# Listing the second round's rows by themselves in a routed expert layer, and choosing tiles 5 and 6's experts before tile 6's row passes

## The chip, the cores and the metric

One core of one Trainium2 chip runs the whole layer as a single program. The metric is the device time in microseconds (us), smaller is better. Engines are named as in the profile: PE is TensorE, DVE VectorE, ACT ScalarE, POOL GpSimd, SP SyncE, which issues most transfers.

## The reference

One decoder layer on 1024 tokens of width 1024: a joint projection, three mixers (RWKV-7, RG-LRU, stick-breaking attention), an output projection with a residual and layer norm, then a mixture of 16 experts, of which each token takes two out of one group of four, and a second layer norm. The part around the change:

```python
x = layer_norm(ALPHA * x + mix, ln1_g, ln1_b)
scores = softmax(x2d @ router_w + router_b)            # 16 experts in 4 groups
sel = argmax(sum of the two best of each group)        # one group
top_vals, top_idx = lax.top_k(cand, 2)                 # two experts in it
gates = top_vals / jnp.sum(top_vals, -1, keepdims=True)
# assignments sorted by expert, padded to blocks; per block:
h  = jax.nn.silu(xb @ w_gate[e]) * (xb @ w_up[e])
yb = (h @ w_down[e]) * g[:, None]
acc = acc.at[tok].add(yb)
x = layer_norm(ALPHA * x + moe, ln2_g, ln2_b)
```

## The kernel before

Tokens lie in 8 tiles of 128 rows (`NT = 8`). After the mixers PE multiplies tile after tile by the output weights (`out_pe`; a tile has two halves of eight contraction steps, each step is two matmul records in the profile). DVE adds the residual and takes the moments (`out_residual`), ACT normalises (`out_norm_act`), DVE applies the norm's gain and bias to the whole tile (`out_gain`, `out_bias`, one pass of 1024 columns each). The router's logits come from small products made beside this (`logits_dve`). `choose` picks group and experts for a run of tiles: first tiles 0 to 4, then 5 and 6 (turn 2), then 7 (turn 3); in it DVE subtracts the maximum, ACT takes exponentials (`router_act`), and some twenty short DVE steps follow.

The expert stage runs in rounds of 128 assignments, 19 in this input, about 23 us each. A round gathers its rows from memory (POOL, an indirect transfer into `Xg`), PE transposes them (`xg_transposes`), multiplies by gate and up weights, transposes the hidden values (`hidden_transposes`), and multiplies by the down weights (`down_products`, two halves of four steps); DVE and ACT scale by the gate (`gated`), POOL scatters the rows into the sums. In a round PE already transposes the next round's rows between its own products.

Round 0 is filled early, from tiles 0 to 6 alone (`EARLY = 7`), with rows of the first expert: `early_places_pe` and `early_rows_dve` number and mark them, `early_tokens_pe` and `early_tokens_dve` turn the marks into row numbers (`block_tok[:, 0:1]`). 22 idle matmuls (`keep_clock`) stand between the last tile and round 0. All other assignments get their place when tile 7 has chosen: `router_dve` works out a place for each of the 16 x 128 assignments (two per token), marks it with its round (`in_col`, `col_hot`, 33 columns each) and its row in the round (`row_hot`, 128 columns each), `tokens_pe` sums the marks to the row numbers of all rounds, `block_tokens_dve` writes them, and `gates_dve`, `gates_pe`, `block_gates_dve` do the same for the gates. These products stand by hand between round 0's own (`first_expert_pe`). Nothing reorders: each engine runs its instructions in the written order and waits on semaphores; `step` makes DVE wait for its own last instruction. SP's queue holds the weight loads; `s_gates` at 2 lets the loads from the third expert on start.

## Time and profile before

| | us |
|---|---|
| three runs | 1221.96, 1223.3, 1224.83 |
| median | 1223.3 |
| the profiled execution | 1224.56 |
| its span, first to last instruction | 1222.8 |
| PE busy in the span | 1172.9 (96%) |
| DVE busy | 525.7 (43%) |
| ACT busy | 342.7 (28%) |
| POOL busy | 167.4 (14%) |

Times in the rows are counted from the start of the span. PE's share is high all along, so the shares alone don't say what a change in one place is worth; the place is read from the timelines, where a bracket behind a row gives the idle time ahead of it and what ended it.

### The profile page before, as it was taken

How to read it: one execution, taken by the hardware profiler on the slowest of the kernel's cores; microseconds unless marked ns; L12 is line 12 of the kernel's file. 1: busy time of each engine (PE TensorE's matmuls, PEld its weight loads, DVE VectorE, ACT ScalarE, POOL GpSimd, SP SyncE). 2: the span in 40 equal slices, each digit the busy share in tenths (PEclk: the TensorE clock that was granted, in tenths of full speed). 3: DMA queues.
4: the chain of work that ended last, by engine and by line, in shares of the span. 5: the costliest groups of instructions: out<-in, count | busy, mean ns of one | idle time of the engine just before them, and what ended most of it. 6: DMA issues, size and time to landing. Idle time of an engine off the chain costs nothing.

```text
span 1222.8 us, 26865 instructions
## 1 busy us (share of the span) xinstructions
PE 1172.9 (96%) x11263; PEld 558.1 (46%) x11263; DVE 525.7 (43%) x983; ACT 342.7 (28%) x546; POOL 167.4 (14%) x222
## 2 busy tenths in 40 slices
PE   7999999999989999999899999899999999999995
PEld 3444444444557776777544444333333333333331
DVE  7166532144538777777335456711111111111147
ACT  1044312333335556555532112000010000000044
POOL 4122400000012221121000001011011011011021
PEclk9999999999999999999999999899999999999998
DMA  5111101110000100100270862699779948998566
GB/s 224 52 50 35 37 34 52 35 35 18 0 2 4 38 3 3 38 4 3 71 293 1 329 241 103 238 364 386 286 232 330 332 124 295 348 321 292 172 189 225
DMA packets 63067, 178.40 MB, mean 146 GB/s; under 512 B 3296, under 2 KB 3424, under 8 KB 62960
## 3 DMA queue, kind: packets, MB, share of 16 engines
q1 hardware_dynamic: 56560, 153.70, 34.3%
q0 software_dynamic: 6400, 23.11, 7.3%
q8 instruction: 87, 1.43, 0.5%
q14 instruction: 20, 0.16, 0.0%
HBM read 152.68 MB, written 24.12 MB: 145 GB/s over the span
## 4 chain that ended last, share of the span: by engine, by line
PE 85%; DVE 6%; ACT 3%; issue 3%; DMA 3%; POOL 0%; POOLq 0%; DVEq 0%; SPq 0%; ACTq 0%
PE PS L2202 29%; PE PS L249 10%; PE PS L361 8%; PE PS L1480 8%; PE PS L370 3%; PE PS L822 3%; PE PS L347 3%; PE PS L1157 2%; PE PS L841 2%; PE PS L1166 2%; PE PS L1176 2%; DMA YT<-x1d,RK 2%; PE PS L2182 2%; PE PS L506 1%; PE PS L897 1%
## 5 line engine op out<-in xcount | busy, mean ns | idle before, releaser
L2202 PE MATMUL PS<-ALL,YT 128*32 128x512 f32 (+1 forms) x3648 | 401.7, 596 | 6.3 <-issue 4.6
L2202 PEld LDWEIGHTS PS<-ALL,YT 128*32 128x32 f32 x3648 | 127.8, 110 | 264.5 <-issue 263.6
L1480 PE MATMUL PS<-SQ,YT 128*128 128x512 f32 x256 | 114.3, 596 | 0.6 <-issue 0.6
L2390 DVE TENSOR_TENSOR YT<-YT,PS 128x256 f32<-128x256 f32 x38 | 14.3, 417 | 226.1 <-PE PS L2202 226.1
L361 PE MATMUL PS<-XS 128*128 128x512 f32 x224 | 97.4, 593 | 0.0
L1480 PEld LDWEIGHTS PS<-SQ,YT 128*128 128x128 f32 x256 | 47.7, 190 | 58.9 <-issue 57.8
L361 PEld LDWEIGHTS PS<-XS 128*128 128x128 f32 x224 | 42.3, 190 | 54.4 <-issue 53.9
L2156 POOL DMA_INDIRECT sums<-YT,RK x18 | 29.1, 1617 | 237.0 <-DVE YT L2410 237.0
L2410 DVE TENSOR_SCALAR YT<-PS,RK 128x512 f32<-128x512 f32 x18 | 13.5, 750 | 106.1 <-PE PS L2202 106.1
L822 PE MATMUL PS<-XS 64*64 64x64 f32 x1920 | 48.0, 227 | 7.9 <-ACT XS L979 6.8
L822 PEld LDWEIGHTS PS<-XS 64*64 64x64 f32 x1920 | 37.1, 134 | 25.2 <-ACT XS L979 12.5
L2341 ACT COPY YT<-PS 128x256 f32<-128x256 f32 x19 | 7.1, 372 | 141.8 <-PE PS L2229 141.8
L773 POOL COPY XS<-ident 128x384 f32<-128x384 f32 x16 | 11.4, 737 | 247.7 <-PE PS L370 195.5
L2336 ACT ACTIVATE YT<-PS 128x512 f32<-128x512 f32 x19 | 11.4, 598 | 119.5 <-PE PS L2202 119.5
L1189 ACT COPY XS<-PS 128x512 f32<-128x512 f32 (+3 forms) x72 | 35.0, 487 | 31.8 <-PE PS L1166 31.3
L2350 ACT ACTIVATE YT<-PS,RK 128x512 f32<-128x512 f32 x18 | 12.4, 688 | 110.9 <-PE PS L2202 110.9
L249 PE MATMUL PS<-XS 128*128 128x512 f32 x96 | 43.3, 593 | 0.0
L249 PE MATMUL PS<-SQ,YT 128*128 128x512 f32 x96 | 43.3, 593 | 0.0
L249 PE MATMUL PS<-SQ,XS 128*128 128x512 f32 x96 | 43.2, 592 | 0.0
L1227 DVE TENSOR_TENSOR_SCAN TT<-XS,begin 128x127 f32<-128x127 f32 (+3 forms) x48 | 39.2, 832 | 8.7 <-ACT XS L1209 8.4
L370 PE MATMUL PS<-XS 128*128 128x384 f32 x128 | 41.6, 486 | 0.0
L1166 PE MATMUL PS<-ident,XS 128*128 128x128 f32 x216 | 39.0, 289 | 0.9 <-DVE XS L1246 0.5
(474 smaller groups left out, 1629.1 us busy)
## 6 DMA issues: line engine op xcount, KB each, us to landing
ALL<-in_w_gate SPq DMA_DIRECT2D x16, 2048.0 KB, 13.7
ALL<-in_w_upx SPq DMA_DIRECT2D x16, 2048.0 KB, 12.4
ALL<-in_w_down SPq DMA_DIRECT2D x16, 2048.0 KB, 20.1
XS<-in_w_in SPq DMA_DIRECT2D x21, 512.0 KB, 3.6
XS<-in_xT SPq DMA_DIRECT2D x16, 512.0 KB, 10.8
x1d<-RK SPq DMA_DIRECT2D x9, 512.0 KB, 10.1
SQ<-in_w_out SPq DMA_DIRECT2D x8, 512.0 KB, 4.4
RK<-in_x SPq DMA_DIRECT2D x8, 512.0 KB, 6.6
```

The lines of the kernel that those rows point to most:

```text
L249: m = e.matmul(quarter(p, i), left[:, k * P:(k + 1) * P], right[:, k, :], start=k == 0, stop=k == 3)
L347: m = e.matmul(PS[n][:, half * HB:(half + 1) * HB], XS[:, 8 + n, kt * P:(kt + 1) * P], XS[:, kt, half * HB:(half + 1) * HB], start=kt == 0 ...
L361: m = e.matmul(acc[:, half * HB:(half + 1) * HB], XS[:, 8 + n % 4, kt * P:(kt + 1) * P], XS[:, kt, half * HB:(half + 1) * HB], start=kt == ...
L370: m = e.matmul(acc[:, 0:SBA_W], XS[:, kt, i * P:(i + 1) * P], wv[:, kt, :], start=kt == 0, stop=kt == KT - 1)
L822: ins = e.matmul(acc[to, 3 * n * C:(3 * n + 1) * C], left, right, start=True, stop=True)
L841: ins = e.matmul(block64(RB(2 * (lv % 2)), q, n), block64(M1, q, n), block64(U_, q, n), start=True, stop=True)
L1166: ins = e.transpose(PS[1][:, k * P:(k + 1) * P], E2[u % 2][:, hh, k * P:(k + 1) * P], ident[:, :])
L1189: e.copy(AT2[u % 2][:, hh, 0:w], PS[1][:, 0:w]).then_inc(s_bt, 1)
L1227: e.tensor_tensor_scan(R[:, 0:w - 1][:, ::-1], keep[:, 1:w][:, ::-1], begin[:, HB - w + 1:HB][:, ::-1], 0.0, ALU.mult, ALU.max).then_inc(s ...
L1480: ins = e.matmul(PS[i % 2][:, half * HB:(half + 1) * HB], YT[:, kt, i * P:(i + 1) * P], WO[kt][:, half * HB:(half + 1) * HB], start=kt == ...
L2156: e.indirect_dma_start(sums, bass.IndirectOffsetOnAxis(put_tok, 0), Yb, None, compute_op=ALU.add)\
L2202: ins = e.matmul(acc[r, :], rows[:, r], right, start=start, stop=stop)
```

## The change

Four things are moved or split. The choice for tiles 5 and 6 goes ahead of tile 6's gain and bias: the gain now stands inside `choose`, the bias behind it. PE's last half tile is cut at other steps around `early_places_pe` and `early_tokens_pe`, and the early masks and two steps of the gates (`top_gates`, split off `gates_of_chosen`) move ahead of the early row numbers. A new product, `next_tokens_pe`, sums the marks of the rows alone for round 1: an assignment whose row number within round 1 is not between 0 and 127 matches no column; `next_tokens_dve` writes these 128 row numbers. The marks for all rounds (`marks_dve`) and their product (`tokens_pe`) come later in round 0, behind them the gates. Rows of marks are made by one wide instruction instead of 7 or 8 of 128 columns, from integers instead of bf16.

```diff
 after_delta_pe
-            out_pe(e, 7, [1], OUT_KT[:6])
+            out_pe(e, 7, [1], OUT_KT[:2])
             early_places_pe(e)
-            out_pe(e, 7, [1], OUT_KT[6:7])
+            out_pe(e, 7, [1], OUT_KT[2:5])
             early_tokens_pe(e)
-            out_pe(e, 7, [1], OUT_KT[7:])
+            out_pe(e, 7, [1], OUT_KT[5:])
 after_delta_dve
-                out_gain(e, i)
-                out_bias(e, i)
+                if i < EARLY - 1:
+                    out_gain(e, i)
+                    out_bias(e, i)
             choose(e, 5, EARLY, 2)
+            out_bias(e, EARLY - 1)
             early_rows_dve(e)
+            top_gates(e, 0, EARLY)
             early_tokens_dve(e)
...
-            early_masks_dve(e)
 choose
-            if turn == 3:
-                out_gain(e, NT - 1)
+            if turn > 1:
+                out_gain(e, b - 1)
             e.wait_ge(s_qa, turn)
 early_rows_dve (the masks were early_masks_dve)
-            for i in range(EARLY):
-                ins = e.tensor_scalar(early_hot[:, i * P:(i + 1) * P], row_iota, early_at[:, i:i + 1], None, ALU.is_equal)
-            ins.then_inc(s_qd, 1)
+            TTo(early_hot.rearrange("p (i c) -> p i c", c=P), under(row_iota, EARLY), over(early_at, P), ALU.is_equal)\
+                .then_inc(s_qd, 1)
+            step(e, e.tensor_single_scalar(early_not, early_at, P, ALU.is_ge))
+            step(e, TTo(te(am)[:, 0:EARLY, TURN[0]], te(am)[:, 0:EARLY, TURN[0]], early_not, ALU.mult))
+            ahead(e, s_hd, s_hd2, s_yd, s_htd)
 router_dve
+            go(e.scalar_tensor_tensor(place_r, at_base, -float(P), at_diff, ALU.add, ALU.add))
             step(e, TTo(place_i, at_base, at_diff, ALU.add))
...
+            nh = next_hot.rearrange("p (k c) -> p k c", c=P)
+            for k in range(2):
+                TTo(nh[:, k * NT:(k + 1) * NT, :], under(row_iota, NT), over(place_r[:, k * NT:(k + 1) * NT], P),
+                    ALU.is_equal).then_inc(s_hot, 1)
...
+        def next_tokens_dve(e):
+            wait(e, s_idp, 1)
+            step(e, e.tensor_copy(place_f[:, 1:2], next_sum[:, 0:1]))
...
+            e.scalar_tensor_tensor(block_tok[:, 1:2], place_f[:, 1:2], -1.0, empty[:, 1:2], ALU.add, ALU.add).then_inc(s_idx, 1)
...
+        def next_tokens_pe(e):
+            for n in range(2 * NT):
+                if n % NT == 0:
+                    e.wait_ge(s_hot, n // NT + 1)
+                ins = e.matmul(next_sum, next_hot[:, n * P:(n + 1) * P], next_of[:, n % NT, :], start=n == 0,
+                               stop=n == 2 * NT - 1)
+            ins.then_inc(s_idp, 1)
 moe_pool, scatter
+                e.wait_ge(s_idx, 3)
 first_expert_pe
                 up_products(e, slots[1])
-                tokens_pe(e)
+                next_tokens_pe(e)
                 hidden_transposes(e, i, 0)
...
                     xg_transposes(e, half)
+                tokens_pe(e)
+                down_products(e, i, slots[2], 1, range(2, FT - 1))
                 gates_pe(e)
...
-                down_products(e, i, slots[2], 1, range(2, FT))
+                down_products(e, i, slots[2], 1, range(FT - 1, FT))
 moe_dve, round 0
+            next_tokens_dve(e)
             hidden(0)
+            first_gates_dve(e)
+            hidden_turned(0)
+            marks_dve(e)
+            gate_of(0)
+            rows_turned(0)
             block_tokens_dve(e)
-            hidden_turned(0)
+            top_gates(e, EARLY, NT)
             step(e, gates_of_chosen(e, EARLY, NT))
             gates_dve(e)
-            gate_of(0)
-            rows_turned(0)
-            block_gates_dve(e)
             e.wait_ge(s_ys, 16)
             gated(0, Yb)
+            block_gates_dve(e)
```

What stands in a row on DVE where tile 6's choice ends, before (the last two steps of the choice, the early masks' input, places and marks, the first row-number step) and then now; L1393 is tile 6's bias, L1883 and L1884 are the masks, L1837 and L1838 `top_gates`:

```order
L1824 TENSOR_TENSOR RK<-RK 128x32 x2
L1870 TENSOR_SCALAR RK<-RK 128x7
L1872 TENSOR_TENSOR RK<-PS,RK 128x7
L1874 TENSOR_SCALAR YT<-RK 128x128 x7
L1879 COPY RK<-PS 128x1
```

```order
L1829 TENSOR_TENSOR RK<-RK 128x32 x2
L1393 TENSOR_TENSOR RK<-RK,TT 128x1024
L1878 TENSOR_SCALAR RK<-RK 128x7
L1880 TENSOR_TENSOR RK<-PS,RK 128x7
L1881 TENSOR_TENSOR YT<-RK 128x896
L1883 TENSOR_SCALAR RK<-RK 128x7
L1884 TENSOR_TENSOR RK<-RK 128x7
L1837 TENSOR_TENSOR RK<-RK 128x2x28
L1838 TENSOR_REDUCE RK<-RK 128x2x7
L1889 COPY RK<-PS 128x1
```

The bias pass came in ahead of the marks, and masks and gate sums came in between the marks and the row numbers.

PE in round 0 from the list's product to the end of the round, before and then now; L2028 and L2056 are `tokens_pe`, L2048 is `next_tokens_pe`, L2182 and L2211 transpose round 1's rows, L2035 and L2063 are the gates, L2202 and L2231 expert products:

```order
L2028 MATMUL PS<-YT 128x66 x16
L2220 REGISTER_ALU
L2223 MATMUL PS<-ident,YT 128x128 x2
L2229 MATMUL PS<-ident,YT 128x128 x2
L2202 MATMUL PS<-ALL,YT 32x512 x24
L2268 REGISTER_ALU
L2182 MATMUL PS<-ident,YT 128x128 x8
L2035 MATMUL PS<-YT 128x99 x16
L2273 TENSOR_LOAD RK
L2202 MATMUL PS<-ALL,YT 32x512 x8
```

```order
L2048 MATMUL PS<-RK,YT 128x2 x16
L2249 REGISTER_ALU
L2252 MATMUL PS<-ident,YT 128x128 x2
L2258 MATMUL PS<-ident,YT 128x128 x2
L2231 MATMUL PS<-ALL,YT 32x512 x24
L2297 REGISTER_ALU
L2211 MATMUL PS<-ident,YT 128x128 x8
L2056 MATMUL PS<-YT 128x66 x16
L2231 MATMUL PS<-ALL,YT 32x512 x4
L2063 MATMUL PS<-YT 128x99 x16
L2304 TENSOR_LOAD RK
L2231 MATMUL PS<-ALL,YT 32x512 x4
```

The wide list moved behind the transposes, with the gates' product one down step behind it.

DVE in the same round, from the gates of tile 7 to the copy of the turned rows (L2400) before, and from that copy (L2431) on now; L1970 to L1974 and L1990 to L1994 split the gates in three, L1976 and L1996 are the gate marks, L1982 to L1985 of now the row numbers of all rounds:

```order
L1836 RECIPROCAL RK<-RK 128x1
L1837 SCALAR_TENSOR_TENSOR RK<-RK 128x2
L1970 CAST YT<-RK 128x16
L1971 TENSOR_TENSOR RK<-RK,YT 128x16
L1972 CAST YT<-RK 128x16
L1973 TENSOR_TENSOR RK<-RK,YT 128x16
L1974 CAST YT<-RK 128x16
L1976 TENSOR_TENSOR YT<-YT 128x16x33 x3
L2405 COPY RK<-RK 128x1
L2400 COPY YT<-PS 128x512
```

```order
L2431 COPY YT<-PS 128x512
L1982 COPY RK<-PS 128x31
L1983 TENSOR_SCALAR RK<-RK 128x31
L1984 SCALAR_TENSOR_TENSOR RK<-PS,RK 128x31
L1985 SCALAR_TENSOR_TENSOR RK<-RK 128x31
L1837 TENSOR_TENSOR RK<-RK 128x2x4
L1838 TENSOR_REDUCE RK<-RK 128x2
L1843 TENSOR_TENSOR RK<-RK 128x1
L1844 RECIPROCAL RK<-RK 128x1
L1845 SCALAR_TENSOR_TENSOR RK<-RK 128x2
L1990 CAST YT<-RK 128x16
L1991 TENSOR_TENSOR RK<-RK,YT 128x16
```

Now the copy of the turned rows stands ahead of tile 7's gates; two casts, one subtraction and the three gate marks follow the last row.

## Rows read from the trace of the kernel before

**Rows 1.** The page's chain of waits, shares of the span by engine.

```profile
PE 85%; DVE 6%; ACT 3%; issue 3%; DMA 3%; POOL 0%; POOLq 0%; DVEq 0%; SPq 0%; ACTq 0%
```

**Rows 2.** PE by lines, 794.33 to 1186 us: busy us, mean ns, idle before, releaser.

```profile
L2202 PE MATMUL PS<-ALL,YT 128*32 x3272 | 357.7, 593 | 5.3 <-issue 4.6
```

**Rows 3.** PE's timeline, tile 7 to round 0: start us, us, what, idle before.

```profile
719.43 32.86 PE L1480 MATMUL PS<-SQ,YT 128*128 128x512 f32 x76
752.53 0.18 PE L1994 MATMUL PS<-RK 128*128 128x7 bf16 x1 [0.24 <-DVE RK L1822]
...
754.55 0.31 PE L2003 MATMUL PS<-YT 128*128 128x2 bf16 x7 [0.72 <-DVE YT L1874]
...
755.67 4.91 PE L808 MATMUL PS<-restart,identb 128*128 128x512 bf16 x22
760.76 1.09 PE L2182 MATMUL PS<-ident,YT 128*128 128x128 f32 x8 [0.18 <-DMA YT<-x1d,RK]
762.29 4.50 PE L2202 MATMUL PS<-ALL,YT 128*32 128x512 f32 x40 [0.44 <-ACT YT L2329]
```

**Rows 4.** PE's timeline, round 0 from the up products to round 1.

```profile
767.47 9.65 PE L2202 MATMUL PS<-ALL,YT 128*32 128x512 f32 x88
778.15 0.43 PE L2028 MATMUL PS<-YT 128*128 128x66 bf16 x8 [1.03 <-DVE YT L1952]
779.46 0.43 PE L2028 MATMUL PS<-YT 128*128 128x66 bf16 x8 [0.87 <-DVE YT L1952]
...
781.82 8.03 PE L2202 MATMUL PS<-ALL,YT 128*32 128x512 f32 x48 [0.64 <-DVE YT L2396]
789.78 1.09 PE L2182 MATMUL PS<-ident,YT 128*128 128x128 f32 x8
790.71 0.91 PE L2035 MATMUL PS<-YT 128*128 128x99 bf16 x16
791.55 1.92 PE L2202 MATMUL PS<-ALL,YT 128*32 128x512 f32 x16
794.33 6.21 PE L2202 MATMUL PS<-ALL,YT 128*32 x56 [0.86 <-issue]
```

**Rows 5.** Stretches: length, busy of PE, PEld, DVE, ACT, POOL; granted clock; DMA.

```profile
583.00:585.80 2.80, 1.29 (x25) 0.85 (x17) 0.69 (x1) 2.77 (x5) 0.00 (x0) 1.00 0.00 0
586.00:589.20 3.20, 3.20 (x20) 1.12 (x22) 0.00 (x0) 0.24 (x1) 0.00 (x0) 0.50 0.00 0
592.80:594.20 1.40, 0.08 (x2) 0.00 (x0) 0.00 (x0) 1.37 (x3) 0.00 (x0) 1.00 0.00 0
777.20:780.40 3.20, 1.09 (x18) 0.81 (x18) 3.17 (x20) 0.00 (x0) 0.00 (x0) 1.00 0.14 54
780.50:787.20 6.70, 6.06 (x31) 1.89 (x34) 4.74 (x20) 0.37 (x1) 1.58 (x3) 0.50 0.23 73
```

**Rows 6.** DVE's timeline: tile 6's gain and bias, its choice, the early marks.

```profile
745.31 1.23 DVE L1388 TENSOR_TENSOR RK<-RK,SQ 128x1024 f32<-128x1024 f32 x1 [0.76 <-ACT RK L1412]
746.57 1.22 DVE L1393 TENSOR_TENSOR RK<-RK,TT 128x1024 f32<-128x1024 f32 x1
...
748.41 0.18 DVE L1792 TENSOR_TENSOR RK<-RK 128x16 f32<-128x16 f32 x1 [0.30 <-ACT RK L1989]
...
753.17 1.23 DVE L1874 TENSOR_SCALAR YT<-RK 128x128 bf16<-128x128 bf16 x7
```

**Rows 7.** DVE's timeline in round 0: marks, row numbers, gates, gate marks.

```profile
776.71 2.69 DVE L1952 TENSOR_SCALAR YT<-RK 128x128 bf16<-128x128 bf16 x16
...
780.43 0.18 DVE L1962 COPY RK<-PS 128x32 f32<-128x32 f32 x1
...
781.59 0.16 DVE L1833 TENSOR_TENSOR RK<-RK 128x8 f32<-128x8 f32 x1
...
783.61 2.01 DVE L1976 TENSOR_TENSOR YT<-YT 128x528 bf16<-128x528 bf16 x3
```

**Rows 8.** POOL's timeline: the gathers of round 0 and of round 1.

```profile
756.32 1.11 POOL L2134 DMA_INDIRECT YT<-x1d,RK  x1 [0.29 <-POOL RK L2132]
...
783.65 1.01 POOL L2147 DMA_INDIRECT YT<-x1d,RK  x1 [0.79 <-POOL RK L2144]
```

## What I predicted, before the changed kernel had run

> **What bounds the kernel now.** I read the chain of waits first: TensorE (PE) carries 85% of it [rows 1]. From 794.33 us to the end of the expert rounds PE runs through, with 5.3 us idle in 3272 matmul records, 4.6 of them loop turns [rows 2]. So any time by which the second round starts earlier or later than 794.33 is handed on to the end, and the question is only when that round starts. I therefore read PE's own timeline from the last output tile to 794.33 [rows 3, 4]: each bracket there is time in which PE stood. It stands 0.24 and 0.72 us in tile 7, 0.18 and 0.44 before round 0, then 1.03, 0.87 and (after two transposes) 0.64 in the middle of round 0. Third, the granted clock by stretches [rows 5]: it is 1.00 (2.4 GHz) up to 780.4 and 0.50 (1.2 GHz) from 780.5 to 787.2, after 3.2 us in which PE was busy for 1.09. The price is in rows 4: 48 down-product matmuls took 8.03 us, where 88 took 9.65 us before (0.11 each, so 5.28 for 48): 2.75 us. Around 781 there are thus nearly 5 us to be had: waits and lost clock. Last, VectorE (DVE) over the same time, as it is what PE waits for [rows 6, 7].
>
> **Part 1: the choice ahead of tile 6's row passes.** Before, gain and bias (1.23 and 1.22) stand ahead of the choice, and the first step that needs the exponentials is at 748.41 [rows 6]. Now two short steps go ahead while ScalarE still normalises tile 6, the gain fills the wait for the exponentials, and that step follows the gain directly, at about 746.5: 1.9 us earlier. PE, though, now stops for the choice after two of the eight contraction steps of its last half tile instead of six. By 32.86 us for 76 matmuls [rows 3] one takes 0.43; eight fewer end at 752.29 - 3.44 = 748.85. The choice comes to PE at 752.53 - 1.9 = 750.65. So PE stands 1.8 us, where it stood 0.24 + 0.72 = 0.96. The second of those goes: the bias (1.22) now lies between choice and early marks, so the marks start near 753.17 - 1.9 + 1.22 - 0.1 = 752.4, take about 1.07 as one instruction of 896 (1.22 x 896/1024) and end at 753.45, when PE has done its next three steps (six matmuls, 2.6 us). Net: the tile ends 0.65-0.8 us later; I take 0.65.
> Here a rule speaks against the change. The row shows seven 128-column marks in 1.23 us, 0.18 each, and a 1024-column two-input instruction in 1.22 [rows 6]; two of those stand for 16 small ones in 2.69 [rows 7]. The Trainium skill, VectorE: DVE Perf Modes, "The perf-mode tier table", caps `tensor_tensor` at 1x with 32-bit data and lets `tensor_scalar` on bf16 reach 4x. By the rates alone 2048 elements at 0.96 GHz would take 2.13 us against 0.53, an estimate from that page. The rows decide: at 128 columns the fixed part swallows the rate, and the merged form is even 0.25 us shorter.
> Behind the marks DVE now also does the masks, five semaphore increments and two gate steps before it turns to the first round's rows; the rows are ready somewhere between 0.2 and 0.9 us earlier. That is covered: the 22 clock-keeping matmuls now end at 755.67 + 0.65 + 4.91 = 761.2, and the gather, which was just late at 760.76 [rows 3], is not the last any more. PE's transposes start 0.45 later, but ScalarE's copy was waiting for its own exponentials before, so round 0 starts at about 762.4, **+0.1**.
>
> **Part 2: only the second round's list.** Tile 7's chain on DVE comes out level: the tile arrives 0.65 later, and two gate steps and the masks with their increments, together about as much, have left it. Before, rounds and rows of all assignments are marked, the last mark at 776.71 + 2.69 = 779.4. Now the mark instructions of rounds (about 1.7 us) are left for later and two 1024-column instructions (2.45) mark the rows: done at about 777.0. PE ends its up products at 777.12 + 0.1. So the waits of 1.03 and 0.87 go, to be followed by 16 narrow matmuls (0.7). What is late next: the list's four short steps on DVE (0.8, each 0.18 or so as the one at 780.43 [rows 7], and its wait) now stand ahead of the hidden products, so the list is ready at 778.6 and half the hidden products at 779.1, while the narrow matmuls end at 777.9; PE stands 1.2 there and 0.2 before the down products, which start at 780.0 instead of 781.82: **-1.8**. If the clock stays up, the 48 matmuls take 5.28: transposes for round 1 at 785.3 instead of 789.78, **another -2.7**. The gather must keep up: the list is ready at 778.6 instead of 781.3, its DMA goes out at 780.9 instead of 783.65 [rows 8]; the first gather took 756.32 to 760.76, 4.4 us, so this one lands near 785.3, just in time. The queue behind: SP's loads of later weights wait for this gather (earlier) and for the gates (some 4 us later); the loads are for experts two rounds off, and PE waits for none now [rows 2], so I cost them at nothing; if that cover were gone, a 4 us delay would show there once.
>
> **Part 3: what was put off comes due.** (a) The list of all other rounds (16 matmuls, between 0.43 x 2 and 0.91 for the wider gate products [rows 4]) is now behind the transposes: **+0.7**. (b) The gates. Before, DVE had made the gate marks by 783.61 + 2.01 = 785.62 [rows 7], five microseconds ahead of PE's gate matmuls at 790.71: cost nothing. Now DVE first copies the turned rows, which waits for PE's transposes, then waits for (a), and only then, in program order: four list steps (0.9, the first at 780.43 before), five gate steps, five splits and three products (781.59 to 785.62, 4.03 us, [rows 7]). So gate marks are ready about 4.9 us after (a). In that time PE has one of the four down-product steps left ahead of the gate matmuls, 8 matmuls, 0.9-1.0 us. PE stands **+4.0 to 4.1**. Nothing else can fill it: the gate matmuls are next on PE's queue, with the last down step behind them, and behind that DVE's and ScalarE's scaling, the scatter and round 1.
> Sum at full clock: 0.1 inside the -1.8; -1.8 - 2.7 + 0.7 + 4.07 = +0.3.
> (c) The clock at the new stall. No row shows this stall; the nearest are rows 5. After 3.2 us with 1.09 busy the clock fell for 6.7 us, which cost 2.75; after 583.0 to 585.8 with 1.29 of 2.80 busy it fell for at least 3.2 us at full load, worth 1.6; after one gap of 1.4 us at 592.8 it stayed. A 4 us stall with some 1 us of work before it and narrow matmuls behind it is nearest to the first. Part of the slow stretch would lie in the stall itself and in the 0.86 us loop turn [rows 4], so between 0 (it stays) and 2.75 is lost; I take **+2.2**. Total +2.5.
>
> **Frame.** The profiled execution took 1224.56 us, its span 1222.8, the 1.76 around it unchanged. 1224.56 + 2.5 = 1227.1. It lies 1.3 above the median 1223.3, inside the runs (1221.96 to 1224.83); I forecast 1227.0 and let the range take up that 1.3 below.
>
> **Rivals.**
> A, not slower: the gate wait is there, but the clock does not fall in it, so the lost 2.75 of before is swapped for the stall and nothing more. Against it: both falls in rows 5 came after less idle time. Price +0.3, 1224.9, or 1223.6 with the 1.3. It decides at a clock of 1.00 from the transposes to round 1.
> B, slower still: the clock falls a second time, at the 1.8 us gap in tile 7 or around 777 to 780, where PE still stands 1.4 us with narrow matmuls between. For it: 583.0 to 585.8 fell with 1.5 idle in two gaps; against: 592.8. Price 1.0 to 2.75 on top: 1228 to 1229.8.
> C, the wide marks, whose spread-out integer input no row shows at this size, run well behind the 1.22 of the 1024-column row, at worst at twice that. The list would come up to 2.45 later and PE would wait for it as before: 1229.5. The rows of 128 and of 1024 columns speak against it. The Trainium skill's tier table, named above, points this way.
> D, faster by more than 2.45: PE's stall would have to be below 1.5 us, so DVE's 4.9 us chain would have to run beside the transposes. Its order forbids that; I keep a small chance for what I overlook.
> That the change does not do what it says cannot be: the order on each engine is written by hand. But its aim is thin: round 1's gather was not waited for in before (no idle at 789.78 [rows 4]).
>
> **Chances.** Forecast 0.47 (own range 1225.3 to 1228), A 0.17, B 0.27, C 0.03, D 0.06. About 0.2%, 2.45 us, is what a measurement here can tell from no change. Above 1225.75 lie most of the forecast (0.40), B and C: slower 0.70; A and the forecast's lower edge: 0.24; faster 0.06. The range 1223.8 to 1229.8 leaves out the lowest of A with D, and the top of B.
>
> **What the profile after would show.** Right: the idle before the gate matmuls is about 4 us and names DVE's gate products; no idle before the narrow list matmuls; down products of round 0 at 0.11 each; about 1.8 us of idle before the place matmuls in tile 7; the clock at 0.50 at the start of round 1. Wrong: the gate matmuls without idle, or round 1 before 794 on a trace whose round 0 starts near 762.4; wide marks well over 1.3 us each; PE waiting for the second gather.

## The result: slower by 2.3 us, as forecast, with two terms of the sum off

| | us | |
|---|---|---|
| before, same chip | 1223.81 (1221.96 to 1226.01, 13 runs) | |
| after | 1226.08 (1224.96 to 1230.16, 13 runs) | ratio 1.0023 [1.0014, 1.0032] |
| profiled execution of after | 1225.17, span 1223.3 | before: 1224.56, span 1222.8 |

The forecast was 1227.0, slower by over 0.2%. The difference of the medians is 2.27 us, that of the means 2.78, and the ratio is worked out from all the runs. The two profiled executions differ by only 0.5 in span, so the first thing to read is where the traces differ outside the code that was changed. PE's timeline ahead of the output stage, before and then after (start us, us, what, idle before); the code is the same in both:

```profile
585.44 3.39 PE L506 MATMUL PS<-TT,head_ones 128*128 128x512 f32 x4 [1.04 <-ACT TT L1267]
...
599.76 1.10 PE L1480 MATMUL PS<-SQ,YT 128*128 128x512 f32 x2 [0.64 <-issue]
```

```profile
585.14 1.98 PE L506 MATMUL PS<-TT,head_ones 128*128 128x512 f32 x4 [1.02 <-ACT TT L1267]
...
597.84 1.10 PE L1480 MATMUL PS<-SQ,YT 128*128 128x512 f32 x2 [0.64 <-issue]
```

In before the clock was 0.50 in this stretch [rows 5], in after it was 1.00; the same four matmuls took 3.39 and 1.98. The output stage starts 1.92 us earlier in the traced execution of after, for no reason that lies in the change. Take that out and the spans differ by 2.4, between the difference of the medians and that of the means. All lengths below are counted from the stage's or round's own start, so that this shift drops out.

**The profile after.** The page's busy times and its chain of waits, which answers to [rows 1]:

```profile
PE 1170.5 (96%) x11279; PEld 558.5 (46%) x11279; DVE 528.5 (43%) x970; ACT 342.5 (28%) x546; POOL 167.0 (14%) x224
...
PE 87%; DVE 4%; ACT 3%; DMA 3%; issue 3%; POOL 0%; POOLq 0%; DVEq 0%; SPq 0%; ACTq 0%
```

PE is as busy as before and still carries the chain: nothing in the shares tells that 2 us were lost. PE's timeline from tile 7 to round 0, for [rows 3]:

```profile
748.64 0.18 PE L2014 MATMUL PS<-RK 128*128 128x7 bf16 x1 [1.71 <-DVE RK L1827]
...
751.50 0.32 PE L2023 MATMUL PS<-YT 128*128 128x2 bf16 x7
...
759.08 1.04 PE L2211 MATMUL PS<-ident,YT 128*128 128x128 f32 x8
760.36 4.50 PE L2231 MATMUL PS<-ALL,YT 128*32 128x512 f32 x40 [0.24 <-ACT YT L2360]
```

From the output stage's first matmul to round 0's first product it is 162.52 us (597.84 to 760.36), before 162.53: with the last tile cut as it is here, the choice made earlier is worth nothing. The two waits of 0.24 and 0.72 became one of 1.71, and two waits in front of round 0 shrank. Round 0, for [rows 4]. Two things are called gates, as in the kernel: "gate matmuls" are PE's sixteen that sum the gates of the chosen experts (L2063; L2035 in before), "gate marks" and "gate steps" are what DVE makes for them, and a round's "first gate product" is its first expert matmul (L2231; L2202 in before):

```profile
775.13 0.55 PE L2048 MATMUL PS<-RK,YT 128*128 128x2 bf16 x16
776.94 0.44 PE L2252 MATMUL PS<-ident,YT 128*128 128x128 f32 x2 [1.26 <-DVE YT L2421]
...
777.99 5.36 PE L2231 MATMUL PS<-ALL,YT 128*32 128x512 f32 x48 [0.28 <-DVE YT L2427]
783.34 1.09 PE L2211 MATMUL PS<-ident,YT 128*128 128x128 f32 x8
784.27 0.67 PE L2056 MATMUL PS<-YT 128*128 128x66 bf16 x16
784.87 1.06 PE L2231 MATMUL PS<-ALL,YT 128*32 128x512 f32 x8
789.93 1.52 PE L2063 MATMUL PS<-YT 128*128 128x99 bf16 x16 [3.99 <-DVE YT L1996]
```

The list's matmuls no longer wait, the 48 down products take 5.36 instead of 8.03, and then PE stands 3.99 us for DVE's gate marks (L1996). What DVE does there, for [rows 6, 7] (its timeline):

```profile
750.24 1.09 DVE L1881 TENSOR_TENSOR YT<-RK 128x896 bf16<-128x896 int32 x1
...
752.08 0.22 DVE L1837 TENSOR_TENSOR RK<-RK 128x56 f32<-128x56 f32 x1 [0.44 <-DVE RK L1884]
...
772.87 2.36 DVE L1951 TENSOR_TENSOR YT<-RK 128x1024 bf16<-128x1024 int32 x2
...
779.82 2.36 DVE L1976 TENSOR_TENSOR YT<-RK 128x1024 bf16<-128x1024 int32 x2
...
785.07 0.18 DVE L1982 COPY RK<-PS 128x31 f32<-128x31 f32 x1
...
787.92 1.95 DVE L1996 TENSOR_TENSOR YT<-YT 128x528 bf16<-128x528 bf16 x3
```

Between 785.07, when the long list can be read, and 789.87, when the gate marks are done, lie 4.8 us of DVE steps in program order. The first four of them are the list; the gates themselves need nothing of it. And the granted clock (stretch: length, busy of PE, PEld, DVE, ACT, POOL; clock; DMA), for [rows 5]:

```profile
777.20:780.40 3.20, 2.92 (x28) 1.17 (x30) 2.97 (x9) 0.37 (x1) 1.21 (x2) 1.00 0.03 5
780.50:787.20 6.70, 5.43 (x60) 2.41 (x52) 4.17 (x15) 0.59 (x1) 0.18 (x1) 1.00 0.66 198
788.00:794.50 6.50, 4.55 (x32) 1.91 (x36) 2.86 (x6) 0.69 (x1) 0.00 (x0) 0.50 0.36 147
```

The clock held where it had fallen before, and fell some 2 us into the stall. PE's waits for gathered rows in the later rounds, of before and then of after (us in total, times, longest):

```profile
PE PS L2182 <- DMA YT<-x1d,RK: 0.2, 1, 0.2
```

```profile
PE PS L2211 <- DMA YT<-x1d,RK: 1.6, 2, 1.1
```

So the balance of the two traces is: -1.92 ahead of the output stage, 0 in it, +1.57 from round 0's first product to round 2's (54.98 before, 56.55 after), +0.90 from there to the last sums, where waits for gathered rows are 1.4 longer and the stops at the loop turns 0.3 shorter.

### The profile page after: what moved, and what is told of

Same layout as the page of the kernel before. It is cut to its first block, busy times and chain, and to the rows that moved or that the text cites. A ratio compares the mean times of both kernels' runs of the same rounds, so it can differ in the third digit from the quotient of the medians.

```text
span 1223.3 us, 26887 instructions
## 1 busy us (share of the span) xinstructions
PE 1170.5 (96%) x11279; PEld 558.5 (46%) x11279; DVE 528.5 (43%) x970; ACT 342.5 (28%) x546; POOL 167.0 (14%) x224
## 4 chain that ended last, share of the span: by engine, by line
PE 87%; DVE 4%; ACT 3%; DMA 3%; issue 3%; POOL 0%; POOLq 0%; DVEq 0%; SPq 0%; ACTq 0%
PE PS L2231 30%; PE PS L249 10%; PE PS L1480 8%; PE PS L361 8%; PE PS L370 3%; PE PS L822 3%; PE PS L347 2%; PE PS L1157 2%; PE PS L841 2%; PE PS L1166 2%; PE PS L1176 2%; DMA YT<-x1d,RK 2%; PE PS L2211 2%; PE PS L506 1%; PE PS L897 1%
## 5 line engine op out<-in xcount | busy, mean ns | idle before, releaser
L2231 PE MATMUL PS<-ALL,YT 128*32 128x512 f32 (+1 forms) x3648 | 400.8, 595 | 4.7 <-issue 3.4
L2231 PEld LDWEIGHTS PS<-ALL,YT 128*32 128x32 f32 x3648 | 127.1, 110 | 261.7 <-issue 260.9
```

The lines of the kernel that those rows point to most:

```text
L2231: ins = e.matmul(acc[r, :], rows[:, r], right, start=start, stop=stop)
```

## The experiments

Two theories stood against each other at first. **S**: the loss is the gate stall, since DVE takes the gates last. **K**: the loss is the clock, which falls in the stall and around it. A third, **L**, came up for the later waits: the loads of later weights, now let go 4.4 us later counted from round 0 (794.80 after 760.36, before 792.33 after 762.29), collide with the gathers. Ratios are to the old kernel on the same chip. All stretches are read from PE's timelines in the same way; they are gathered in one table further down, under the names given with each result.

### The gates first

On DVE, the gate steps go ahead of the copy of the turned rows and of the long list. The list's sums get a PSUM bank of their own, since list and gates would otherwise share one; for that PE waits once for the list to be read, behind its last down step.

```diff
-        in_rounds, gates_in = PS[2][:, 7 * P:7 * P + 2 * NCOL], PS[2][:, 6 * P:6 * P + 3 * NCOL]
+        in_rounds, gates_in = PS[0][:, HB:HB + 2 * NCOL], PS[2][:, 6 * P:6 * P + 3 * NCOL]
...
                 down_products(e, i, slots[2], 1, range(FT - 1, FT))
+                e.wait_ge(s_idx, 3)
...
             marks_dve(e)
-            gate_of(0)
-            rows_turned(0)
-            block_tokens_dve(e)
             top_gates(e, EARLY, NT)
             step(e, gates_of_chosen(e, EARLY, NT))
             gates_dve(e)
+            gate_of(0)
+            rows_turned(0)
+            block_tokens_dve(e)
```

> Edit to the changed kernel: on DVE the gates of tile 7 and their marks come before the copy of the turned rows, and the list of all rounds gets a PSUM bank of its own, so that PE's gate matmuls need not wait for DVE to have read it. Theory (the cost of the change is DVE's order in round 0: a 4.0 us stall before the gate matmuls, and the clock lost in it): the idle before the gate matmuls falls from 3.99 to below 0.6 us, the clock stays at 1.00 to round 1, the stretch from round 0's first gate product to round 2's falls from 56.55 us to about 52, and the time from 1226.1 to 1220.5-1222.5. Rival 1 (the stall hides another wait of the same length, such as that for the second gather or for a weight load): the idle stays at 2-4 us under another releaser, time within 1.5 us of the changed kernel. Rival 2 (the clock falls there whatever PE waits for): idle gone, clock at 0.50 all the same, time 1222-1224.

Measured (gates_early): 1223.6, ratio 0.9992 [0.9981, 1.0003]. PE's timeline:

```profile
779.36 7.05 PE L2231 MATMUL PS<-ALL,YT 128*32 128x512 f32 x48 [0.28 <-DVE YT L2428]
...
788.88 0.92 PE L2063 MATMUL PS<-YT 128*128 128x99 bf16 x16
...
792.23 8.36 PE L2231 MATMUL PS<-ALL,YT 128*32 x76 [1.44 <-issue]
```

The stall is gone and with it the whole loss, though here the clock fell in the down products (7.05 instead of 5.36) and PE stood 1.44 before round 1; with that the time missed the expected 1220.5 to 1222.5. The order of DVE's steps, with the marks and the list themselves as in after but for the bank and PE's one wait, decides between slower and level. That is theory S, shown.

### Idle matmuls in the stall

```diff
                 down_products(e, i, slots[2], 1, range(2, FT - 1))
+                keep_clock(e, PS[0][:, 0:HB], 16)
                 gates_pe(e)
```

> Edit to the changed kernel: 16 idle matmuls of 128x512 bf16 (0.22 us each, 3.6 us) between the last but one down step and the gate matmuls of round 0; nothing waits less. Theory (the stall costs its 4.0 us and, apart from that, a fallen clock): the gate matmuls start as late as before, the clock stays at 1.00, the 16 gate matmuls take 0.91 instead of 1.52 us and the down step behind them 1.0 instead of 1.9; the loop turn of 0.86 us that was hidden behind slow matmuls comes back; round 0 to round 2 falls from 56.55 to about 55.1, time 1224.3-1225.5, and the runs lie closer together than 1224.96 to 1230.16. Rival (the clock costs nothing that counts, A of the prediction): time and stretch as in the changed kernel within 0.4 us, same spread.

Measured (stall_filled): 1226.64, ratio 1.0022 [1.0011, 1.0034]: nothing won. PE's timeline:

```profile
787.90 3.63 PE L808 MATMUL PS<-restart,identb 128*128 128x512 bf16 x16
791.96 0.92 PE L2063 MATMUL PS<-YT 128*128 128x99 bf16 x16 [0.43 <-DVE YT L1996]
792.80 1.06 PE L2231 MATMUL PS<-ALL,YT 128*32 128x512 f32 x8
795.49 13.94 PE L2231 MATMUL PS<-ALL,YT 128*32 x128 [1.62 <-issue]
```

At full clock the gate matmuls take 0.92 (after: 1.52) and the last down step 1.06 (1.94), but PE then stands 1.62 us before round 1, where after has no gap. From the gate matmuls' start to round 1's it is 3.53 here and 3.40 in after: the half clock at the stall was hidden behind the turn of the loop. In this execution the clock fell earlier, at 778 to 781, so the run by itself doesn't price the fall; "Idle matmuls at both places", the last experiment, does.

### The choice undone

The changed kernel with part 1 taken back: order of gain, bias, choice, masks and cuts of the last tile as before; of the edit the cuts are shown.

```diff
-            out_pe(e, 7, [1], OUT_KT[:2])
+            out_pe(e, 7, [1], OUT_KT[:6])
             early_places_pe(e)
-            out_pe(e, 7, [1], OUT_KT[2:5])
+            out_pe(e, 7, [1], OUT_KT[6:7])
             early_tokens_pe(e)
-            out_pe(e, 7, [1], OUT_KT[5:])
+            out_pe(e, 7, [1], OUT_KT[7:])
...
```

> Edit to the changed kernel: the choice for tiles 5 and 6, tile 6's gain and bias, the early masks, the two gate steps and the cuts of PE's last half tile stand as in the kernel before; the wide marks and everything in round 0 stay changed. Theory (the choice's 1.9 us is given back by the earlier cut on PE and by the bias behind it): from the start of the output stage to round 0's first gate product 162.5 us, within 0.3 of both kernels, and the time within 0.5 us of the changed kernel, 1225.6-1226.6. Rival (the earlier choice is worth 1-2 us in the changed kernel): the stretch grows by 1-2 us and the time to 1227-1228.

Measured (choice_undone): 1227.42, ratio 1.0025 [1.0012, 1.0038]; the time missed the expected 1225.6 to 1226.6, the stretch did not. From the output stage to round 0 it takes 162.43 us, against 162.52 and 162.53. The stall is there as in after:

```profile
792.69 1.09 PE L2065 MATMUL PS<-YT 128*128 128x99 bf16 x16 [3.99 <-DVE YT L1998]
```

As it stands, part 1 is worth 0.1 us at most, either way; the loss is in the list and the gates.

### Idle matmuls in the old kernel

```diff
                 up_products(e, slots[1])
+                keep_clock(e, PS[2][:, 0:HB], 8)
                 tokens_pe(e)
```

> Edit to the kernel before: 8 idle matmuls of 128x512 bf16 (1.8 us) between the up products of round 0 and the product of the list, where PE stands 1.03 us; its marks come no earlier. Theory (the 2.7 us that the down products of round 0 gain in the changed kernel are clock, not the shorter list): the clock stays at 1.00 or falls for a shorter time, the 48 down-product matmuls take 5.3-6.5 us instead of 8.03; the second gather, 4.4 us behind 783.65, then ends the gain at 1.0-1.7 us: round 0 to round 2 falls from 54.98 to 53.3-54, time 1222-1223. Rival (the down products were slow for another reason, such as the gather or the weight loads on their memory): they take 7.5-8.1 us with the clock at 1.00, time as before.

Measured (before_filled): 1222.27, ratio 0.9984 [0.9975, 0.9994]: faster than both kernels. PE's timeline, then the clock (columns as in [rows 5]):

```profile
779.93 5.36 PE L2202 MATMUL PS<-ALL,YT 128*32 128x512 f32 x48 [0.88 <-DVE YT L2397]
786.26 1.10 PE L2182 MATMUL PS<-ident,YT 128*128 128x128 f32 x8 [0.97 <-DMA YT<-x1d,RK]
```

```profile
780.50:787.20 6.70, 5.73 (x57) 2.36 (x49) 3.08 (x10) 0.25 (x1) 1.58 (x3) 1.00 0.26 78
```

The down products' 2.7 us are the clock and nothing else: eight matmuls that compute nothing win them without any new list. Then the second gather becomes what PE waits for, 0.97 us. Against this wait, which the old kernel did not have, the change's earlier list would be worth something.

### Weight loads earlier, and later

In the changed kernel, SP lets loads 6 to 8 go when the gate matmuls have ended; in the old one, it holds them until round 1's gate products have ended.

```diff
-            wait(e, s_gates, 2)
+            wait(e, s_gp, 1)
```

```diff
             wait(e, s_gates, 2)
+            e.wait_ge(s_g1, 2)
```

> The changed kernel, but SP lets the weight loads 6 to 8 go when PE's gate matmuls have ended (791.4 in the changed kernel's trace), not when VectorE has read their sums as well (794.80 for the first load). Theory L: PE's waits for later gathers are what the late loads cost, since loads and gathers then meet; the first of these loads goes about 2 us ahead of round 1's start or level with it, the waits (1.6 us in the changed kernel, 0.2 in the old one) fall to 0.5 or less, and the time by about 1 us: ratio to the old kernel 1.0014 instead of 1.0023. Rival: the waits come with where the rounds fall, or change from execution to execution; then they stay between 1 and 2 us and the time at 1226.

> The old kernel, with the same three loads held until round 1's gate products have ended: about 798.5 instead of 792.33, 4 us behind round 1's start instead of 2 ahead of it. Theory L: waits for later gathers rise from 0.2 us to 2 to 3 (the choice undone, with the loads 1.1 behind the start, had 2.9), and the time by 1.5 to 3 us: 1.0012 to 1.0025. Rival: the loads are for experts two rounds off and nothing waits, as the prediction had it: waits under 0.5, time within 0.5 of the old kernel's.

Measured: loads_early 1227.46 (eight runs), ratio 1.0035 [1.0021, 1.0049]; late_loads 1223.18, ratio 0.9991 [0.9983, 1.0]. SP's timeline of loads_early and its PE waits for gathers, then the same two of late_loads:

```profile
793.38 0.37 SPq L2088 DMA_DIRECT2D ALL<-in_w_gate  x1
```

```profile
PE PS L2211 <- DMA YT<-x1d,RK: 0.7, 2, 0.4
```

```profile
799.74 0.37 SPq L2060 DMA_DIRECT2D ALL<-in_w_gate  x1
```

```profile
PE PS L2183 <- DMA YT<-x1d,RK: 0.8, 2, 0.4
```

Held until 7.2 us after round 1's start (792.56), the loads cost the old kernel nothing in time and 0.6 us of waits; let go 1.9 ahead of it (793.38 against 795.27), they did not make the changed kernel faster. So theory L does not carry the loss. The waits for gathers range from 0.2 to 0.8 in the four profiles with the old order and from 0.5 to 2.9 in the ten with the new list. Among these the three with the loads let go earlier have the 0.5, 0.7 and 1.1, and the other seven 0.8 to 2.9, so the waits may follow the loads; the time did not. From round 2 to the last sums it takes 391.8 to 392.3 us with the old order and 391.7 to 395.0 with the new list (after: 392.7). Whether the change adds to the later waits, the 0.90 us of the balance, is not settled.

### Gates first, and idle matmuls behind the list

```diff
                 next_tokens_pe(e)
+                keep_clock(e, PS[2][:, 0:HB], 5)
                 hidden_transposes(e, i, 0)
```

> The changed kernel with the gate steps first, and five idle matmuls behind the sixteen of the second round's list, where PE stood 1.26 us. Theory: the clock's fall at 779 to 783, which the gates-first run had (down products 7.05 instead of 5.36), goes: 1.7 us off the stretch from round 0 to round 2 (53.62 to about 52), the time 1222.1, ratio 0.998. Rival: the second gather, out at 780.21 and some 4.4 us on its way, lands at 784.6, when the faster down products end too, and becomes what PE waits for, as in the old kernel filled (0.97 us): then only 0.7 is won, 1222.9 to 1223.3.

The DVE order, the bank and PE's wait are those of "The gates first". Measured (gates_early_filled): 1223.15, ratio 0.9995 [0.9986, 1.0004]. The clock held, the down products took 5.36, no gather was late in round 0; round 0's first product to round 2's took 52.93 instead of 53.62. That is 0.7 of the 1.7 hoped for. The rest turned up before round 1, where PE now stands 2.30 us instead of 1.44. It was not the gather, as the rival had it.

### All mended

The kernel of the section above, with the loads let go at the end of the gate matmuls (the edit of loads_early) and the last tile cut 4, 3, 1.

```diff
-            out_pe(e, 7, [1], OUT_KT[:2])
+            out_pe(e, 7, [1], OUT_KT[:4])
             early_places_pe(e)
-            out_pe(e, 7, [1], OUT_KT[2:5])
+            out_pe(e, 7, [1], OUT_KT[4:7])
             early_tokens_pe(e)
-            out_pe(e, 7, [1], OUT_KT[5:])
+            out_pe(e, 7, [1], OUT_KT[7:])
```

> The one before, with the loads let go at the end of the gate matmuls, and the last output tile cut 4, 3, 1 where the change cut it 2, 3, 3. Theory: against the one before, later gather waits 0.5 or less instead of about 1.4 (0.9 won), and PE's 1.71 us in tile 7 gone, of which 0.3 to 0.8 reaches round 0, since ScalarE's copy of the turned rows ended only 0.24 behind PE there: 1220.6 to 1221.2, ratio 0.9970 to 0.9975, under the old kernel filled (0.9984). Rival: the first gather, not PE, sets round 0's start, and the loads cost nothing: the time of the one before.

Measured (all_mended): 1222.15, ratio 0.9988 [0.9978, 0.9998]: faster than both kernels, but not than the old kernel with eight idle matmuls (0.9984; the intervals overlap), and not the expected 1220.6 to 1221.2. PE's timeline, then the list's last step on DVE:

```profile
748.72 0.18 PE L2014 MATMUL PS<-RK 128*128 128x7 bf16 x1
...
758.60 1.09 PE L2211 MATMUL PS<-ident,YT 128*128 128x128 f32 x8 [0.99 <-DMA YT<-x1d,RK]
...
789.93 13.94 PE L2231 MATMUL PS<-ALL,YT 128*32 x128 [2.32 <-issue]
```

```profile
786.92 0.19 DVE L1985 SCALAR_TENSOR_TENSOR RK<-RK 128x31 uint32<-128x31 f32 x1
```

PE's 1.71 us in tile 7 are gone, and 0.99 of them came back as a wait for the first gather: most of what PE no longer waits for on DVE, it waits for on the transfer. From the output stage to round 0 it takes 162.02 us (161.83 in turn_early, the next kernel, with the same cut) instead of 162.52. So the earlier choice is worth 0.5 to 0.7 us once PE stops for it later in the tile, which the change's own cut hid.

### The stop before round 1

PE's load of the round count is moved ahead of the transposes for round 1, in the kernel of the section above (all mended) and in the filled old one.

```diff
+                e.wait_ge(s_tab, 1)
+                e.reg_load(end, tab[0:1, T_END + 1:T_END + 2])
                 e.wait_ge(s_xg, 16 * (i + 2))
...
-                e.wait_ge(s_tab, 1)
-                e.reg_load(end, tab[0:1, T_END + 1:T_END + 2])
```

> all_mended with PE's load of the round count moved ahead of the transposes for round 1, eight matmul groups earlier. Theory T: the 2.32 us in which PE stood before round 1 (releaser: issue) are that load and the loop's branch behind the wait for the gates; with the load done early the stop falls to 0.8 to 1.4, the stretch from round 0's first product to round 1 from 30.00 to 28.9 to 29.4, and the time by 0.6 to 1.1: 1221.3. Rival: the stop is the branch and the tables that round 1 reads on PE, not this load: still 2.3, and 1222.2.

> The old kernel filled (eight idle matmuls ahead of the old list), with the same move of the round count's load. Theory T: the 0.84 us stop before round 1 falls to 0.2 or less, the stretch from 30.46 to 29.8, unless the round count (the tables' copy on VectorE) comes later than the transposes and PE then waits for it: the time 1221.7, ratio 0.9980. Rival: the stop stays at 0.8 and the time at 1222.3, ratio 0.9984.

Measured: turn_early 1222.34, ratio 0.9993 [0.9983, 1.0003], its stop 2.33 us; before_filled_turn 1222.32, ratio 0.9992 [0.998, 1.0004], its stop 0.84. PE's timeline of the one and of the other:

```profile
790.05 15.64 PE L2231 MATMUL PS<-ALL,YT 128*32 x128 [2.33 <-issue]
```

```profile
790.97 13.94 PE L2202 MATMUL PS<-ALL,YT 128*32 x128 [0.84 <-issue]
```

Both stops are what they were; moving this load does not shorten them, and what in the turn of the loop takes the time stays open. One candidate for the longer stop no run takes out: every kernel with the gates first also has PE's wait for the list (`e.wait_ge(s_idx, 3)`) behind the last down step. In the three with the clock held, DVE ended the list 1.42 us after the gate matmuls had begun (787.11 and 785.69 in all_mended), and round 1 came 2.8 us behind that; in gates_early it ended 0.11 after, and the stop is 1.44. In turn_early the clock fell at this stop: round 1's first 128 matmuls took 15.64 instead of 13.94.

### Idle matmuls behind the list, in the changed kernel

> The changed kernel with five idle matmuls behind the sixteen of the second round's list, and nothing else; the gate stall stays. Theory K: in the four profiles so far that had the change's PE order there and nothing else at this place, but not in the changed kernel's own, the clock fell to 0.50 at 778 to 784 behind PE's 1.26 us of idle time; round 0's first product to round 1's start took 34.5 us with the fall (loads_early, stall_filled, choice_undone) and 32.97 without (the changed kernel). So the fall is what makes most runs of the changed kernel slower than its profiled one: here the stretch takes 32.9, the down products 5.36, and the median falls by 1.0 to 1.5, to a ratio of 1.0010 to 1.0015. Rival: the fall near 778 is rare in the timed runs, and the stall alone makes the 1.0023: the ratio stays at 1.0020 to 1.0030.

The edit is the one of "Gates first, and idle matmuls behind the list", without the gates first. Measured (list_filled): 1229.04 in six runs, ratio 1.0048 [1.0033, 1.0063]. Stretches, columns as above:

```profile
778.00:783.00 5.00, 5.00 (x48) 1.69 (x48) 4.14 (x6) 0.10 (x1) 1.03 (x2) 1.00 0.33 105
787.90:794.60 6.70, 4.73 (x32) 1.91 (x36) 3.02 (x7) 0.69 (x1) 0.00 (x0) 0.50 0.34 141
```

The clock held at 778, and the down products took 5.36. But it fell in the stall instead, and round 0 to round 2 took 56.52, as in after (56.55). Nothing was won: expectation K fails. The median is even 3 us above after's. The trace shows 2.15 of this behind round 2, where it takes 408.54 us to the end (after: 406.39). ScalarE waits for a late gather of the sums, and the last four matmuls run at a clock that fell to 0.50. ScalarE's and PE's timelines:

```profile
1207.04 1.06 ACT L2547 ACTIVATE TT<-XS 128x1024 f32<-128x1024 f32 x1 [2.16 <-DMA XS<-sums,RK]
```

```profile
1210.88 3.65 PE L2354 MATMUL PS<-XS 128*128 128x512 f32 x4 [1.97 <-ACT XS L2382]
```

In after this wait is 0.16 and the four matmuls take 1.95; choice_undone has a wait of 2.10 at the same place. Whether the other five runs of list_filled had it too, and why, is not shown.

### Idle matmuls at both places

```diff
                 next_tokens_pe(e)
+                keep_clock(e, PS[2][:, 0:HB], 5)
...
                 down_products(e, i, slots[2], 1, range(2, FT - 1))
+                keep_clock(e, PS[0][:, 0:HB], 18)
                 gates_pe(e)
```

> The changed kernel with idle matmuls at both places: five behind the second round's list, eighteen (16 took 3.63 us and left 0.43) in the gate stall. Theory S: with the clock at 1.00 at both, what is left of the change's loss is the stall, since PE does nothing that counts in it: round 0's first product to round 1's start about 33.0 us (32.04 in the old kernel with its fall, 30.46 in the old kernel filled), to round 2's about 56.0 (54.98 and 53.41), and the time above the old kernel's still, ratio 1.0010 to 1.0020. Rival: the fall moves on once more, to the stop of about 1.6 us before round 1, and costs round 1's first products 1.5 to 1.7 (as in turn_early): round 0 to round 2 57.5, ratio 1.0025 to 1.0045.

Measured (both_filled): 1225.15, ratio 1.0018 [1.0009, 1.0027]. PE's timeline, then the clock:

```profile
779.17 5.36 PE L2231 MATMUL PS<-ALL,YT 128*32 128x512 f32 x48 [0.28 <-DVE YT L2429]
...
787.18 4.06 PE L808 MATMUL PS<-restart,identb 128*128 128x512 bf16 x18
791.24 0.92 PE L2063 MATMUL PS<-YT 128*128 128x99 bf16 x16
...
794.83 13.94 PE L2231 MATMUL PS<-ALL,YT 128*32 x128 [1.68 <-issue]
```

```profile
787.20:792.00 4.80, 4.80 (x38) 2.41 (x34) 3.64 (x14) 0.00 (x0) 0.18 (x1) 1.00 0.93 373
792.00:796.00 4.00, 2.32 (x24) 0.59 (x24) 1.69 (x8) 0.69 (x1) 0.99 (x1) 1.00 0.01 4
```

With the clock at 1.00 from round 0 to round 2, the changed kernel is still slower than the old one, whose clock falls. That is theory S a second time, and it gives the clock its price.

### The stretches side by side

From round 0's first gate product to round 1's and round 2's, in us, read from each kernel's PE timeline:

| kernel | to round 1 | to round 2 | idle before the gate matmuls | clock at 0.50 near |
|---|---|---|---|---|
| before | 32.04 | 54.98 | 0 | 781 |
| late_loads | 31.68 | 54.64 | 0 | 778 |
| before_filled | 30.46 | 53.41 | 0 | none |
| before_filled_turn | 30.35 | 53.29 | 0 | none |
| after | 32.97 | 56.55 | 3.99 | 788 |
| list_filled | 32.92 | 56.52 | 3.99 | 788 |
| both_filled | 33.28 | 56.20 | filled | none |
| stall_filled | 34.54 | 57.46 | filled, 0.43 | 778 |
| loads_early | 34.45 | 57.57 | 3.99 | 778, 791 |
| choice_undone | 34.59 | 57.82 | 3.99 | 779, 793 |
| gates_early | 30.49 | 53.62 | 0 | 779 |
| gates_early_filled | 29.98 | 52.93 | 0.21 | none |
| all_mended | 30.00 | 52.95 | 0.21 | none |
| turn_early | 30.00 | 54.65 | 0.25 | 790 |

Every kernel with the stall, filled or not, has 56.2 or more to round 2; every one without has 55.0 or less.

## Why the forecast held, and which steps did not

- **Part 1, +0.1**: right. PE's idle time in tile 7 was 1.71 (1.8 forecast), the mark instruction of 896 columns 1.09 (1.07), and the net effect 0.0. Where the code has the masks' semaphore increments (four, not five), DVE shows 0.44 us of idle time, ahead of 752.08; nothing on PE waited for it.
- **Part 2, -1.8 and -2.7**: right. The down products start 17.63 us after round 0 instead of 19.53, which is -1.90; the 48 matmuls and what follows to the transposes take 5.35 instead of 7.96, which is -2.61. The gather, out at 778.84, was not waited for.
- **Part 3a, +0.7**: right, 0.60.
- **Part 3b, +4.0 to 4.1**: right, 3.99, with the releaser as named.
- **The sum at full clock, +0.3**: wrong; the term is missing that the moved down step needs. The prediction let one step of eight matmuls run ahead of the gate matmuls and counted it as work that is gone behind them. Ahead of them it cost 1.06. Behind them nothing became shorter: from the gate matmuls to round 1 it is 3.62 in before, with two steps, and 3.59 in both_filled, with one, because the stop at the turn of the loop grew from 0.86 to 1.68. At full clock the change thus gives -1.91 - 2.48 + 5.66 - 0.03 = +1.24 against before (the 5.66 being 6.59 us from transposes to gate matmuls less 0.93), as both_filled's 33.28 less 32.04 shows. The wait that was to come due and its length were right; what it cost beside it was not.
- **(c) the clock at the stall, +2.2**: the mechanism was right, the size was not. It did fall there, from 787.8 to 794.6 in after. But the 6.8 us at half clock lay over the rest of the stall, where PE had nothing to do, over the turn of the loop, which took no longer by it (3.40 us from the gate matmuls to round 1 in after, 3.59 in both_filled), and over 1.3 us of round 1. After's 56.55 less both_filled's 56.20 is 0.35. The prediction had named stall and loop as cover, and then took a value near the top of its own 0 to 2.75.
- **Rival B, a second fall around 777 to 780**: it came in four of the five profiles that have the new list's 1.26 us of idle time unfilled there, after's own being the fifth; 57.57 in loads_early less 56.55 in after puts it at 1.0, the lower end of its price. So the second fall is more common in the traces than the forecast's 0.27 for B, but B's time, 1228 and more, did not come, and list_filled, where the clock held at this place, was no faster.
- **The later loads at nothing**: right for the loads, by late_loads. After had 1.4 us more of waits for gathers than before, and its cause is open.
- **The frame**: two errors of opposite sign, 0.97 too little for the moved step and up to 1.85 too much for the clock, and a profiled execution of before that lies 0.75 above the median. The waits behind round 2, at nothing in the forecast, added 0.90 in the trace. That the sum came within 1 us is in part luck.
- **Rival C, wide marks**: two 1024-column instructions took 2.36, 1.18 each, against 2.45 forecast and 2.69 for the sixteen of 128 columns [rows 7]. The rows decided this, as the prediction had it, and the wide marks cost nothing. The Trainium skill, VectorE: DVE Perf Modes, "The perf-mode tier table", caps `tensor_tensor` at 1x with 32-bit data. The trace agrees: 2.36, against 2.13 by that rate alone, an estimate from the page. Its 4x for `tensor_scalar` is given for 2048 elements in one instruction, and no run here shows that size; sixteen of 128 columns were not faster.

## What to carry to other kernels

When a step is taken out of the critical engine's way, list what is put behind the next thing that engine will wait for: here DVE's 4.8 us of list and gate steps cost more than the shorter list had won, though the gates needed nothing of the list, and swapping two groups of instructions brought the loss back. Work that is moved from behind a wait to ahead of it is not free because its total is the same; look at whether what is left behind the wait is set by that work or by something else. And before building a shorter chain to win back matmul time, see in the granted clock whether a few idle matmuls win the same.

## What the runs showed of the hardware

The clock's falls are not a property of the code alone. The same instructions with nearly the same idle time (0.47 to 0.49 and 1.02 to 1.04 us ahead of the four matmuls of line 506) ran at 0.50 in five of the fourteen profiles (3.39 to 3.68 us) and at 1.00 in nine (1.98 or 1.99); a fall at 354 to 358 came in some profiles and not in others, also with nothing edited there. The output stage began at 599.03 to 600.41 us in the five and at 597.80 to 598.43 in the nine, so two profiles can differ by 2 us ahead of anything that was changed. Idle matmuls did hold the clock at the places they filled: none of the seven profiles with them behind or ahead of the list has the fall near 778, and six of the seven without have it.

The stop of PE before round 1, with no releaser in the profile, was 0.84 to 0.87 us where the gate matmuls had two down steps behind them at full clock, 1.44 to 2.33 with one, and 0 to 0.44 at half clock. The time from the start of the gate matmuls to round 1 was 3.35 to 3.63 in most kernels whatever ran in it, and 4.2 in the three that had the gates first, with PE's wait for the list, and the clock held.
